# Dilated attention: where the third pattern is summed, and how heads share the division

**Profiler page.** The page is one execution under the profiler, slowest core; times in us unless marked ns, Lnnn a source line. Parts: engine busy times, 40 slices in busy tenths (PEclk is TensorE's granted clock), DMA queues, the critical chain, the costliest instruction groups (busy, mean ns, idle before and its releaser), DMA issues.

```text
span 1875.5 us, 32642 instructions; the slowest of 8 cores (1870.4 to 1875.5 us)
## 1 busy us (share of the span) xinstructions
PE 1801.8 (96%) x12032; PEld 893.3 (48%) x12032; DVE 778.3 (41%) x1037; ACT 951.3 (51%) x1560; POOL 107.2 (6%) x118
## 2 busy tenths in 40 slices
PE   5999999999999999999999999999999999999998
PEld 2445555544444444444544455554444444444444
DVE  4557422383430155006575572224733202550075
ACT  7457777765510244017865586778655003431175
POOL 3000000000000000101020000000000000001000
PEclk9999999999999999999999999999999999999999
DMA  9803425815546556674364123366064455556622
GB/s 229 141 1 47 102 52 96 173 66 76 71 68 85 73 75 83 90 105 82 128 132 68 14 51 91 81 102 196 12 85 73 68 82 75 73 85 102 95 86 113
DMA packets 156314, 165.47 MB, mean 88 GB/s; under 512 B 55296, under 2 KB 141568, under 8 KB 155904
## 3 DMA queue, kind: packets, MB, share of 16 engines
q0 software_dynamic: 89776, 94.08, 36.5%
q1 hardware_dynamic: 66384, 69.30, 12.1%
HBM read 234.38 MB, written 23.07 MB: 137 GB/s over the span
## 4 chain that ended last, share of the span: by engine, by line
PE 86%; ACT 6%; issue 5%; DMA 2%; DVE 1%; ACTq 0%; SPq 0%; POOL 0%; DVEq 0%; POOLq 0%
PE pp L339 41%; PE pp L754 23%; PE pp L697 4%; PE pp L575 4%; PE pp L643 3%; PE pp L602 2%; PE pp L615 2%; PE pp L537 1%; PE pp L650 1%; ACT ebf L1015 1%; DMA wbV<-w_in 1%; PE pp L520 1%; PE pp L787 1%; PE pp L681 1%; ACT rs L1025 1%
## 5 line engine op out<-in xcount | busy, mean ns | idle before, releaser
L1434 DVE SCALAR_TENSOR_TENSOR hidT<-pp,sqr 128x512 bf16<-128x512 f32 x256 | 173.9, 690 | 413.8 <-ACT sqr L1110 413.8
L1110 ACT ACTIVATE sqr<-pp 128x512 f32<-128x512 f32 x256 | 150.9, 596 | 219.9 <-PE pp L339 190.9
L1129 ACT COPY fbuf<-pp 128x512 f32<-128x512 f32 x64 | 37.3, 583 | 388.2 <-PE pp L754 388.2
L754 PE MATMUL pp<-wbA,hidT 128*128 128x512 bf16 x1024 | 224.9, 379 | 0.0
L754 PE MATMUL pp<-wbB,hidT 128*128 128x512 bf16 x1024 | 224.3, 379 | 0.0
L339 PE MATMUL pp<-x2T,wbA 128*128 128x512 bf16 x1024 | 223.6, 379 | 0.0
L339 PE MATMUL pp<-x2T,wbB 128*128 128x512 bf16 x1024 | 223.6, 379 | 0.0
L339 PEld LDWEIGHTS pp<-x2T,wbA 128*128 128x128 bf16 x1024 | 100.2, 98 | 120.8
L339 PEld LDWEIGHTS pp<-x2T,wbB 128*128 128x128 bf16 x1024 | 100.2, 98 | 120.8
L754 PEld LDWEIGHTS pp<-wbB,hidT 128*128 128x128 bf16 x1024 | 100.2, 98 | 119.7
L754 PEld LDWEIGHTS pp<-wbA,hidT 128*128 128x128 bf16 x1024 | 99.7, 98 | 118.6
(11 more groups left out here) (152 smaller groups left out, 2292.5 us busy)
## 6 DMA issues: line engine op xcount, KB each, us to landing
h<-x SPq DMA_DIRECT2D x32, 512.0 KB, 11.9
wbA<-w_mlp_in POOLq DMA_DIRECT2D x16, 1024.0 KB, 11.1
wbB<-w_mlp_in POOLq DMA_DIRECT2D x16, 1024.0 KB, 11.2
wbA<-w_mlp_out POOLq DMA_DIRECT2D x16, 1024.0 KB, 10.8
wbB<-w_mlp_out POOLq DMA_DIRECT2D x16, 1024.0 KB, 11.0
Vn<-v_natural SPq DMA_DIRECT2D x16, 768.0 KB, 6.6
h_between<-h SPq DMA_DIRECT2D x16, 512.0 KB, 2.6
h<-h_between SPq DMA_DIRECT2D x16, 512.0 KB, 13.5
```

The source lines that it names most:

```text
L754: ins = nc.tensor.matmul(bank(OB[tt]), lhsT=hidT[:, blk * 8 + fc, tt * 128:(tt + 1) * 128], rhs=wb[:, fc, :], start=(blk == 0 and fc == 0) ...
L1110: act_(out=sqr[:, q % 2, :], in_=bank(HB[q % 4]), func=AF.Square).then_inc(a_hsq, 1)
L1434: v.scalar_tensor_tensor(out=hidT[:, fb * 4 + q // 2, (q % 2) * 512:(q % 2 + 1) * 512], in0=bank(HB[q % 4]), scalar=0.0, in1=sqr[:, q % 2, ...
```

**Timings so far.**

| what | before |
|---|---|
| time of the runs, us | 1874.18, 1876.13, 2040.8 |
| profiled execution, time / span of the slowest core, us | 1876.55 / 1875.5 |
| spans of all cores, us | 1870.4 to 1875.5 |
| TensorE (PE) busy | 1801.8 us, 96% |
| VectorE (DVE) busy | 778.3 us, 41% |
| ScalarE (ACT) busy | 951.3 us, 51% |
| chain of waits that ended last | PE 86%, ACT 6%, issue 5% |

**Task.**

```python
DIL_PATTERNS = ((128, 1), (512, 4), (2048, 16))     # SEQ 2048, 8 heads of 64, DEPTH 2
for _, dil in DIL_PATTERNS:                          # keys strided by dil, band of 128 keys
    o_g, lse_g = dilated_branch(qd, kd, vd, rel_bias, dil)   # softmax(q k / 8 + bias) v, log of its sum
    outs.append(o_g); lses.append(lse_g)
wts = jax.nn.softmax(jnp.stack(lses, axis=0), axis=0)
o_dil = jnp.sum(wts[..., None] * jnp.stack(outs, axis=0), axis=0)
mix = jnp.concatenate([o_gla, o_dil], axis=-1) @ w_out[i]
```

**Modification.** Pattern 16 is multiplied with the values as soon as its exponentials are there, over whole query blocks of 128 columns, in banks of its own (8 more turns of the same three banks a pair). VectorE copies these sums to SBUF in f32 (acc16). At the end of a unit VectorE adds them to the unit's bank twice, once for the numerator (nums) and once for the sum (sums, written to the other head's rows), which frees the bank. When both heads of a quarter are there, ScalarE makes one inverse over 128 rows, and VectorE multiplies once. The load of the first pair's values is issued at another point, and the exponentials of all patterns share three buffers.

```diff
-N16 = 4
+NX = 4 * NDB
+NE = 3
...
-    e16 = nc.alloc_sbuf_tensor_at("e16", [128, 2, 2, SEQ], BF16, offset=h_base + 36864 + 10240)
+    acc16_0 = nc.alloc_sbuf_tensor_at("acc16_0", [128, 2, SEQ], F32, offset=h_base + 36864 + 10240)
...
-    ebf = at("ebf", [128, 3, 1024], BF16)
-    rs = at("rs", [128, 2, 512], F32)
+    ebf = at("ebf", [128, NE, 1024], BF16)
+    cur[0] = inner + 24 * 1024
+    sums = at("sums", [128, 2, 512], F32)
+    nums = at("nums", [128, 2, 512], F32)
+    acc16_1 = at("acc16_1", [128, 2, SEQ], F32)
+    acc16 = (acc16_0, acc16_1)
...
+    def by_unit(view, c):
+
+        return view.rearrange("p (r b c a) -> p c a b r", r=4, b=4, c=4)[:, c]
...
-            def weighted(pr, j, hh):
-
-                b = l * 4 + pr
-                n = b * (NDB - N16) + j - N16
-                if pr == 0 and j == N16 and hh == 0:
+            def bank_free(slot):
+
+                pr, i = slot // 16, slot % 16
+                if i < 8:
+                    nc.tensor.wait_ge(v_e16, (l * 4 + pr) * 8 + i + 1)
+                else:
+                    nc.tensor.wait_ge(v_num, (l * 4 + pr) * 8 + i - 7)
+                    nc.tensor.wait_ge(v_sum, (l * 4 + pr) * 8 + i - 7)
+
+            def weighted(x, hh):
+
+                pr, j = x // NDB, x % NDB
+                c, kind = DOUBLES[j]
+                slot = pr * 16 + (0 if kind == 4 else 8) + 2 * c + hh
+                ob = bank(4 + slot % 3)
+                if x == 0 and hh == 0:
 
                     nc.tensor.wait_ge(v_orn, (l + 1) * 16)
                     nc.tensor.wait_ge(v_U, 30 * (l + 1))
-                if j == N16 and hh == 0:
+                if j == 0 and hh == 0:
                     nc.tensor.wait_ge(d_v[pr % 2], NVD * 16 * (l * 2 + pr // 2 + 1))
-                nc.tensor.wait_ge(a_exp, b * NDB + j + 1)
-                c, kind = DOUBLES[j]
-                unit = pr * 8 + 2 * c + hh
-                ob = bank(4 + unit % 3)
-                first = kind == 0
-                if first and unit >= 3:
-                    nc.tensor.wait_ge(v_amix, l * 32 + unit - 2)
+                nc.tensor.wait_ge(a_exp, l * NX + x + 1)
+                first = kind == 4 or kind == 0
+                if first and slot >= 3:
+                    bank_free(slot - 3)
                 for i in range(1 if (kind == 0 and c == 0) else 0, 4):
-                    if kind < 2:
+                    oc = ob[:, i * 128:(i + 1) * 128]
+                    if kind == 4:
+                        vt = Vn[:, pr % 2, 2, RES16[4 * c + i], 64 * hh:64 * hh + 128]
+                    elif kind < 2:
                         vt = Vn[:, pr % 2, 0, 4 * c + i - 1 + kind, 64 * hh:64 * hh + 128]
                         oc = ob.rearrange("p (r a) -> p r a", a=32)[:, :, 8 * i:8 * i + 8]
                     else:
                         vt = Vn[:, pr % 2, 1, 4 * (c - 3 + kind) + i, 64 * hh:64 * hh + 128]
-                        oc = ob[:, i * 128:(i + 1) * 128]
-                    ins = nc.tensor.matmul(oc, lhsT=vt, rhs=ebf[:, n % 3, hh * 512 + i * 128:hh * 512 + (i + 1) * 128],
-                                           start=first, stop=False, skip_group_check=True)
+                    ins = nc.tensor.matmul(oc, lhsT=vt, rhs=ebf[:, (l * NX + x) % NE, hh * 512 + i * 128:hh * 512 + (i + 1) * 128],
+                                           start=first, stop=(i == 3 and (kind == 4 or _unit_ends(c, kind))), skip_group_check=True)
                     first = False
-                if hh == 1:
-                    ins.then_inc(p_pv, 1)
-                if _unit_ends(c, kind):
-                    for rho in range(16):
-                        ins = nc.tensor.matmul(ob[:, 32 * rho:32 * rho + 32], lhsT=Vn[:, pr % 2, 2, RES16[rho], 64 * hh:64 * hh + 128],
-                                               rhs=e16[:, pr % 2, hh, rho * 128 + 32 * c:rho * 128 + 32 * c + 32],
-                                               start=False, stop=(rho == 15), skip_group_check=True)
-                    ins.then_inc(p_unit, 1)
-
-            def weighted_behind(pr, j):
-
-                for hh in (1, 0):
-                    jj = j - 1 - hh
-                    if jj >= N16:
-                        weighted(pr, jj, hh)
-                    elif jj < 0 and pr > 0:
-                        weighted(pr - 1, NDB + jj, hh)
-
-            for pr in range(4):
-                for j in range(NDB):
+                ins.then_inc(p_pv, 1)
+
+            for x in range(NX + 2):
+                if x < NX:
+                    pr, j = x // NDB, x % NDB
                     logits(pr, j)
-                    if pr == 0 and j == 0:
+                    if x == 0:
                         last_squares(l)
                     if pr < 3 and j + 1 in PROJ_AT:
                         project(pr + 1, PROJ_AT.index(j + 1))
-                    weighted_behind(pr, j)
-            weighted(3, NDB - 2, 1)
-            weighted(3, NDB - 1, 0)
-            weighted(3, NDB - 1, 1)
-
+                if x >= 2:
+                    weighted(x - 2, 1)
+                if 1 <= x <= NX:
+                    weighted(x - 1, 0)
...
-                    nc.tensor.wait_ge(v_amix, (l * 4 + 4) * 8)
+                    nc.tensor.wait_ge(v_num, (l + 1) * 32)
+                    nc.tensor.wait_ge(v_sum, (l + 1) * 32)
                 elif t % 4 == 0:
-                    nc.tensor.wait_ge(v_amix, (l * 4 + 3) * 8 + t // 2 + 2)
+                    nc.tensor.wait_ge(v_amix, (l * 4 + 3) * 4 + t // 4 + 1)
...
-            def exponential(pr, j):
-                b = l * 4 + pr
-                g = b * NDB + j
-                c, kind = DOUBLES[j]
+            def exponential(x):
+                g = l * NX + x
+                c, kind = DOUBLES[x % NDB]
                 lo = 128 if (kind == 0 and c == 0) else 0
                 nc.scalar.wait_ge(p_qk, g + 1)
-                if kind == 4:
-                    if pr >= 2:
-                        nc.scalar.wait_ge(p_unit, (b - 1) * 8)
-                    elif pr == 0 and c == 0:
-
-                        nc.scalar.wait_ge(v_kd, (l + 1) * 8)
-                        nc.scalar.wait_ge(v_qg, (l + 1) * 16)
-                    elif c == 0:
-
-                        nc.scalar.wait_ge(v_gmix, (l + 1) * 16)
-                    dst = e16[:, pr % 2, :, c * 512:(c + 1) * 512]
-                else:
-                    n = b * (NDB - N16) + j - N16
-                    if n >= 3:
-                        nc.scalar.wait_ge(p_pv, n - 2)
-                    dst = ebf[:, n % 3, :].rearrange("p (h q) -> p h q", h=2)
-                act_(out=dst[:, :, lo:512], in_=PP[g % 2][:, :].rearrange("p (h q) -> p h q", h=2)[:, :, lo:512], func=AF.Exp).then_inc(a_exp, 1)
-
-            def inverse(pr, unit):
-                k = (l * 4 + pr) * 8 + unit
-                hh = unit % 2
-                up = slice(64 * hh, 64 * hh + 64)
-                sp_ = slice(64 * (1 - hh), 64 * (1 - hh) + 64)
-                nc.scalar.wait_ge(p_unit, k + 1)
-                if k >= 2:
-                    nc.scalar.wait_ge(v_amix, k - 1)
-                act_(out=rs[up, k % 2, :].rearrange("p (a b r) -> p a b r", b=4, r=4),
-                     in_=bank(4 + (pr * 8 + unit) % 3)[sp_, :].rearrange("p (r b a) -> p a b r", b=4, r=4), func=AF.Ln).then_inc(a_rln, 1)
+                if g >= NE:
+                    nc.scalar.wait_ge(p_pv, 2 * (g - NE) + 2)
+                act_(out=ebf[:, g % NE, :].rearrange("p (h q) -> p h q", h=2)[:, :, lo:512],
+                     in_=PP[g % 2][:, :].rearrange("p (h q) -> p h q", h=2)[:, :, lo:512], func=AF.Exp).then_inc(a_exp, 1)
+
+            def inverse(pr, c):
+                k = (l * 4 + pr) * 4 + c
+                nc.scalar.wait_ge(v_sum, 2 * k + 2)
+                act_(out=sums[:, c % 2, :], in_=sums[:, c % 2, :], func=AF.Ln).then_inc(a_rln, 1)
                 nc.scalar.wait_ge(a_rln, k + 1)
-                act_(out=rs[up, k % 2, :], in_=rs[up, k % 2, :], func=AF.Exp, scale=-1.0).then_inc(a_rex, 1)
-
-            for pr in range(4):
-                for j in range(NDB):
-
-                    if j - 2 in CHUNK_END:
-                        inverse(pr, 2 * CHUNK_END.index(j - 2))
-                    elif j == 1 and pr > 0:
-                        inverse(pr - 1, 6)
-                    exponential(pr, j)
-                    if j - 3 in CHUNK_END:
-                        inverse(pr, 2 * CHUNK_END.index(j - 3) + 1)
-                    elif j == 2 and pr > 0:
-                        inverse(pr - 1, 7)
-            inverse(3, 6)
-            inverse(3, 7)
-
+                act_(out=sums[:, c % 2, :], in_=sums[:, c % 2, :], func=AF.Exp, scale=-1.0).then_inc(a_rex, 1)
+
+            for x in range(NX + 4):
+                if x < NX:
+                    exponential(x)
+                if x >= 3 and (x - 3) % NDB in CHUNK_END:
+                    inverse((x - 3) // NDB, CHUNK_END.index((x - 3) % NDB))
...
-            def mix(pr, unit):
```

(77 more changed lines are left out.)

**Effect.** The edit cost 1.4% of the run time.

The kernel after took 1.36% longer than the one before: ratio 1.0136, 95% interval [1.0094, 1.0178]. The undisturbed runs of after are 1893.67, 1896.77 and 1917.53 us, those of before 1873.8 to 1876.6 us; disturbed runs, in which a die ran at a lower clock, are left out of every ratio. The profiled execution took 1917.53 us (span 1916.5 us); its slowest core, core 3, began the dilated stage 25 us later than core 4 (224.1 against 199.5 us) after a stretch at a lowered clock (mean 0.82 from 48 to 200 us, against 1.00 on core 4); of the other cores only core 2 did likewise. That loss lies ahead of the changed stage, and it pulls the ratio up: the other two runs of after are 17 and 21 us above the 1876.13 us of before, 0.9 and 1.1%, and core 4 is 18 us longer.

What follows compares the result with a forecast made beforehand. The prediction took TensorE to bound three head pairs of four, with TensorE waiting for ScalarE's exponentials in the last. Sum: 2 x (5.4 + 7 - 1) = 23 us less, 1853 us, 8 in 10 between 1840 and 1867.

Steps and rivals of the forecast that it cites:

- VectorE gets 28 calls a pair in place of 8; at 689 ns each: VectorE, every head pair: 13.8 us more calls, on top of about 11 us in 39 us.
- It fits on average: VectorE's added calls fit a pair on average, though pattern-16 steps with two copies and remaining adds come near the step's length.
- the way to the other side: Adds at twice 689 ns: VectorE needs some 36 us a pair, holding up banks and projections; about 1920 us; over 2% slower: 0.05.
- I give back 1 us a layer: Pattern-16 steps: copies and the previous pair's remaining adds crowd VectorE, and banks free only after their copy; 1 us lost a layer.
- TensorE loses 1.8 us a pair: TensorE, each pair: 128 short matmuls replaced by 32 of 128 columns, 4.5 us becoming 2.7 us.
- shows in full: In the three TensorE-bound pairs of each layer, the matmul saving shortens the time in full, 5.4 us a layer.
- I expect 7 us less a layer: Last pair, without projections: half of ScalarE's inverses go, 4.9 us less, and a release no longer runs through two ScalarE calls.
- The rival that the copies and the moved matmuls cost the time: From the experiments: eight copies and 32 matmuls moved into a pair's first steps; pairs 2 and 3 stay above 41 and 35 us.

**Why the prediction was wrong.**

The forecast was 1853 us, 23 us faster; the kernel became slower, by 17 to 21 us in two of its three runs and by 1.36% in the ratio, which the third run raises. The main cause is one price. VectorE's adds, which join the sums of pattern 16 to each unit (a quarter of the queries of one head), take 1.03 us each in place of 0.69 us when they read an f32 buffer in SBUF at a stride of 2 KB, and they lie between a unit's last matmul and both its free bank and its inverse. With the adds at 0.69 us, the other calls as they were and the permutation to token order left out, the kernel took 1863.5 us, 0.9931 of the time before. A second miss stays even then: the gain was 13 us and not 23.

- **"VectorE gets 28 calls a pair in place of 8; at 689 ns each"**, and "It fits on average". This is the step that failed. 16 of the 28 calls, the adds, took 1030 and 1023 ns. I took the 689 ns from a multiplication that reads PSUM at a stride and SBUF in sequence, and gave it to calls that read SBUF at a stride as well. The forecast named this as the way to the other side, at twice 689 ns and 1920 us. It was one and a half times, at about 1895 us; the range ended at 1867 us and held no room for the half-way case. The Trainium skill, page "SBUF — State Buffer", section "Door 1: The DMA port swizzle", says that SBUF is read by lines of 16 bytes, so that f32 can be strided freely only up to four elements. The 1.03 us at 512 elements against 0.69 us in runs of 32 agree with it.
- **"I give back 1 us a layer"** for the crowded steps at a pair's start. The price was reckoned by VectorE's load. What counted was the wait behind the adds. TensorE's idle time in the stage grew from 10.1 to 20.4 us a layer (core 4, first layer); 7.1 us of that is waiting directly for the adds. ScalarE stood 16.9 us a layer at an inverse whose sums were not there, with the next exponential behind it; it had stood 17.3 us at its inverses before as well, then for matmuls, so not all of this is loss. With the inverse one step later and nothing else changed the kernel took 1882.3 us, 11 to 15 us less than with the change as it was. With the adds short but the multiplication at 2.34 us, VectorE was as busy as in the kernel after and the kernel still took 1877.8 us, the time before.
- **Not in the forecast: the clock.** Between the kernel after and the one with short adds and no permutation the stage differs by 14.7 us (163.9 and 149.2 us, first layer, core 4). 7.9 us of it is idle time of TensorE. The other 6.8 us is busy time of the same matmuls, 143.5 against 136.8 us, at a mean granted clock of 0.94 against 1.00. By these figures a little under half of the loss came with the lower clock, which followed the waits and went with them; this is an estimate, as the ends of matmuls are modelled in the profile.
- **TensorE loses 1.8 us a pair, and this "shows in full"** in the three pairs with projections, 5.4 us a layer. The saved work was right and the "in full" was not. With the short adds TensorE was busy for 37.1 us in pair 1, against 38.8 us before, 1.7 us less; the pair took 39.6 us against 40.05 us, only 0.45 us less, and the rest became idle time. The forecast had called the engine full by 20 us in which it was busy for 19.91; over whole pairs it had been busy for 38.8 of 40.1 us. The work had also moved: the first four steps of pair 1, where the new matmuls and the copies stand, grew from 9.0 to 10.7 us, and the other fifteen shrank from 31.1 to 29.0 us. With the inverse one step later as well, pairs 1 and 2 were 1.3 us shorter than before.
- **"I expect 7 us less a layer"** in the last pair. With short adds it took mostly about 31 us in place of 35.5 us, 4.5 us less; with no adds at all in it, 29.7 to 31.7 us. In the kernel after it was 37.0 to 39.5 us, as the ScalarE time that the shared inverse saved (39 us busy in all) came back as waiting for the adds.
- **The rival that the copies and the moved matmuls cost the time** is refuted as the cause of the slowdown: without adds but with the copies, pair 3 began in steps of 1.3 us, and with short adds, the copies and the moved matmuls all in place, the kernel was faster than before. That they cost part of the missing 10 us is not excluded.

What stays open: what exactly keeps the last 10 us between the forecast and the 1863.5 us. On core 4, first layer, 3.3 us a layer are missing in pairs 0 to 2 (1.1 us gained in place of 5.4 - 1 us) and about 2 us in the last pair. Moving the inverse accounts for at most 4 us of them; other orders at a pair's start were not tried. Whether the adds can be short without a long multiplication, with the result in token order, was not tried either.

**What to carry to other kernels.**

Price a vector call by the row that has the same memory on each side and the same stride, not by the same shape. Then ask what waits for it. Here 128 adds that were 0.34 us longer (44 us of busy time in two layers) cost 30 to 33 us, since they stood between a matmul and its free bank. 32 multiplications that were 1.65 us longer (53 us) cost 14 us at one place in VectorE's order, and 40 us one step later, where the next unit's adds stood right behind them. A call that waits for another engine also holds back what stands behind it on its own engine, as the inverse here held back the next exponential, so its place in the order matters: one step later gained 11 to 15 us with the long adds and next to nothing with short ones, and its own length decides what it collides with there.

**What the runs showed of the hardware.**

- VectorE, 64 x 512 f32, one input in PSUM and one in SBUF: 0.69 to 0.72 us with SBUF in runs of 32 elements (128 bytes) and PSUM in sequence, 1.03 us with SBUF at a stride of 512 elements (2 KB) and PSUM at one of 128. At a stride of 128 elements in PSUM, with SBUF in sequence, the multiplication of before took 0.69 us, so a strided read of PSUM by itself cost nothing there.
- VectorE, 128 x 512, two f32 inputs from SBUF in sequence: 0.69 us with the bf16 output in sequence, 2.34 us with the output at a stride of 16 elements (32 bytes). This strided write thus cost 1.65 us a call, the strided read above 0.34 us. Whether the stride or the 2-byte element makes the write so long was not tried.
- One idle stretch of 1.56 us and a busy time of 1.44 of 3 us were followed by a granted clock of 0.64 over the next 4 us. Weight loads of the 512-column matmuls then started 0.43 us apart, where later eight fitted into 1.41 us. The fall was not the same in each layer or on each core: the same steps took 3.0 or 4.6 us.
